# Attention's score banks from four to three, with the freed PSUM bank given to the pieces

**Profiler page.** One profiled execution on the slowest core, in us unless ns is written; L12 is line 12 of the kernel. 1 busy time (PEld: TensorE's weight loads), 2 busy tenths in 40 slices (PEclk: granted clock), 3 DMA queues, 4 the chain that ended last, 5 costly groups with the idle time before them and its releaser, 6 DMA issues.

```text
span 3014.0 us, 54505 instructions; the slowest of 8 cores (2986.1 to 3014.0 us)
## 1 busy us (share of the span) xinstructions
PE 2828.8 (94%) x18834; PEld 1472.6 (49%) x18834; DVE 1418.9 (47%) x2556; ACT 1165.1 (39%) x2081; POOL 149.0 (5%) x136
## 2 busy tenths in 40 slices
PE   2878999999999998999999999999999999999998
PEld 1444433333433344788888744444444444444443
DVE  2663287765949393888877632224112002111205
ACT  3663266667876413777778700003000000000002
POOL 1000000000000000000000001000000000010010
PEclk9999999999999999999999999999999999999999
DMA  8444643443554594133221479794647463563572
GB/s 198 148 154 97 82 72 63 81 80 66 106 102 91 124 180 130 44 73 72 48 37 62 68 147 159 139 160 85 84 70 98 56 98 52 75 84 64 77 112 112
DMA packets 300294, 290.17 MB, mean 96 GB/s; under 512 B 46976, under 2 KB 264064, under 8 KB 293120
## 3 DMA queue, kind: packets, MB, share of 16 engines
q0 software_dynamic: 217280, 147.69, 36.8%
q1 hardware_dynamic: 82752, 138.99, 14.7%
HBM read 384.01 MB, written 50.33 MB: 144 GB/s over the span
## 4 chain that ended last, share of the span: by engine, by line
PE 85%; DMA 5%; issue 4%; DVE 3%; ACT 1%; another core or an unknown queue 1%; DVEq 0%; SPq 0%; POOL 0%; ACTq 0%; POOLq 0%
PE ps L105 47%; PE ps L565 14%; PE ps L598 5%; PE ps L690 4%; PE ps L562 4%; PE ps L678 4%; PE ps L660 4%; PE ps L578 3%; DMA arena<-w_ob 2%; DMA arena<-w_in 2%; DMA arena<-x_all 1%; PE ps L497 1%; ACT arena L937 0%; DVE arena L1106 0%
## 5 line engine op out<-in xcount | busy, mean ns | idle before, releaser
L105 PE MATMUL ps<-arena 128*128 128x512 bf16 (+2 forms) x8832 | 1618.2, 341 | 49.3 <-DMA arena<-w_in 29.4
L105 PEld LDWEIGHTS ps<-arena 128*128 128x128 bf16 x8832 | 781.0, 98 | 840.5 <-issue 77.2
L565 PE MATMUL ps<-arena 128*128 128x512 bf16 x2048 | 467.2, 383 | 3.6 <-DVE arena L1042 1.9
L892 ACT ACTIVATE arena<-ps,arena 128x512 bf16<-128x512 f32 x576 | 362.3, 692 | 186.7 <-PE ps L578 177.4
L1065 DVE TENSOR_SCALAR_CACHE_REDUCE arena<-arena 128x512 bf16<-128x512 f32 (+7 forms) x160 | 418.0, 2612 | 20.1 <-DVE arena L1059 1.3
L937 ACT ACTIVATE arena<-ps 128x512 bf16<-128x512 f32 x576 | 339.0, 599 | 105.0 <-PE ps L678 81.4
L967 ACT ACTIVATE arena<-ps 128x512 f32<-128x512 f32 x88 | 52.5, 597 | 796.3 <-PE ps L105 796.3
L565 PEld LDWEIGHTS ps<-arena 128*128 128x128 bf16 x2048 | 201.5, 99 | 252.2 <-issue 17.1
L1243 DVE TENSOR_TENSOR arena<-ps,arena 128x512 bf16<-128x512 f32 x88 | 60.9, 692 | 542.7 <-PE ps L105 542.7
L1172 DVE TENSOR_TENSOR arena<-arena 128x512 bf16<-128x512 bf16 x576 | 234.0, 419 | 63.3 <-ACT arena L937 46.8
L690 PE MATMUL ps<-arena 128*128 128x129 bf16 x2304 | 229.9, 222 | 12.5 <-DVE arena L1172 10.8
(11 more groups left out here) (133 smaller groups left out, 1604.5 us busy)
## 6 DMA issues: line engine op xcount, KB each, us to landing
arena<-w_in POOLq DMA_DIRECT2D x23, 2048.0 KB, 20.4
arena<-x_all SPq DMA_DIRECT2D x32, 1024.0 KB, 4.9
arena<-w_ff_gate POOLq DMA_DIRECT2D x22, 1024.0 KB, 10.9
arena<-w_ff_up POOLq DMA_DIRECT2D x22, 1024.0 KB, 15.7
arena<-w_ff_down POOLq DMA_DIRECT2D x12, 1536.0 KB, 19.0
g_s<-arena SPq DMA_DIRECT2D x64, 256.0 KB, 4.1
arena<-g_s SPq DMA_DIRECT2D x64, 256.0 KB, 7.5
v_s<-arena SPq DMA_DIRECT2D x32, 256.0 KB, 4.0
```

The lines of the kernel that those rows point to most:

```text
L105: last = pe.matmul(out, lhsT=lhsT(kc), rhs=rhs(kc), start=kc == 0, stop=kc == n - 1)
L565: mm = pe.matmul(ps[6 + u % 2][:, :], lhsT=WF[u // 8 % 2][:, kc, c * 128:(c + 1) * 128], rhs=xnT[:, kc, th * 512:(th + 1) * 512], start=kc ...
L892: act.activation(out=Rs[N % 8], in_=ps[N % 4][:, :], func=AF.Relu, scale=absw[i % 2][:, h:h + 1]).then_inc(a_R, 1)
```

**Old kernel.**

| what | value |
|---|---|
| median of 3 runs | 3023.46 us |
| the profiled execution's own time | 3015.05 us |
| its span on the slowest core | 3014.0 us |
| spans of the 8 cores | 2986.1 to 3014.0 us |
| mean granted clock of the 8 cores | 0.983 to 0.990 |
| TensorE (PE) busy | 2828.8 us, 94% |
| VectorE (DVE) busy | 1418.9 us, 47% |
| ScalarE (ACT) busy | 1165.1 us, 39% |
| attention, first to last `qk` | 1190.1 to 1720.9 us |
| busy in 1400 to 1450 us of it | PE 47.79, DVE 41.26, ACT 38.68 of 50 us |
| busy in 1650 to 1700 us of it | PE 49.99, DVE 34.76, ACT 41.04 of 50 us |

**Computes.**

```python
# branch B, per block of queries (sel: the top-k keys of the indexer)
c_sel = c_kv[sel]
q_lat = jnp.einsum("bthd,chd->bthc", qb, w_uk)
att = jnp.einsum("bthc,btkc->bthk", q_lat, c_sel) * B_HEAD_DIM ** -0.5
p = jax.nn.softmax(jnp.where(valid, att, -jnp.inf), axis=-1)
o_lat = jnp.einsum("bthk,btkc->bthc", p, c_sel)
out = jnp.einsum("bthc,chd->bthd", o_lat, w_uv)
# branch A, per block of 128 positions and channel group
v = layer_norm(v)
sv = jnp.einsum("gpq,bnqgc->bnpgc", w, v) + b_s
y_a = u * sv
# then: h = x + (g_a * (y_a @ w_oa) + g_b * (y_b @ w_ob)) @ w_out, a SwiGLU FFN and a last RMSNorm
```

**Change tried.** The scores take three banks (0 to 2) in place of four, and `qk` is issued two groups ahead of `pv` in place of three. Bank 3 joins 6 and 7: chunks, turned outputs and pieces go round three banks, and each waits for the use three before it. `Es` and `PTs` stay four buffers each, and the order of work on ScalarE and VectorE stays.

```diff
--- before.py
+++ after.py
@@ -252,7 +252,8 @@
 
     HG = [(i, sg) for i in range(8) for sg in range(i + 1)]
     NH, NG = len(HG), 16 * len(HG)
-    AHEAD = 3
+    AHEAD = 2
+    PJ = (3, 6, 7)
 
     def group(G):
         h, n = divmod(G, NH)
@@ -304,18 +305,18 @@
         return {(4 * T + 3) // 3: T for T in range(8)}.get(h)
 
     pj_free = [(a_pj if e % 2 == 0 else v_pj, e // 2 + 1) for e in range(16)] + [(v_B, 1), (v_B, 2)]
-    chunk_bank = {c: 6 + c % 2 for c in range(16)}
+    chunk_bank = {c: PJ[c % 3] for c in range(16)}
     turn_bank, piece_bank = {}, {}
     for G in range(NG + 8):
         f, p, k = half_at(G), pair_at(G), piece_at(G)
         if f is not None and f % 2 == 0:
-            chunk_bank[f // 2] = 6 + len(pj_free) % 2
+            chunk_bank[f // 2] = PJ[len(pj_free) % 3]
             pj_free.append((a_pj if f // 2 % 2 == 0 else v_pj, f // 4 + 1))
         if p is not None:
-            turn_bank[p] = 6 + len(pj_free) % 2
+            turn_bank[p] = PJ[len(pj_free) % 3]
             pj_free.append((a_yb, p + 1))
         if k is not None:
-            piece_bank[k] = 6 + len(pj_free) % 2
+            piece_bank[k] = PJ[len(pj_free) % 3]
             pj_free.append((v_sv, k + 1))
 
 
@@ -625,9 +626,9 @@
         used = Count()
 
         def bank():
-            if used.n >= 2:
-                pe.wait_ge(*pj_free[used.n - 2])
-            b = 6 + used.n % 2
+            if used.n >= 3:
+                pe.wait_ge(*pj_free[used.n - 3])
+            b = PJ[used.n % 3]
             used.up()
             return b
 
@@ -671,11 +672,11 @@
                 pe.wait_ge(a_pj if sg % 2 == 0 else v_pj, 8 * h + sg // 2 + 1)
             if G % NH == 0:
                 pe.wait_ge(d_qT[h % 4], 16 * (h // 4 + 1))
-            if G >= 4:
-                pe.wait_ge(a_E, G - 3)
+            if G >= 3:
+                pe.wait_ge(a_E, G - 2)
             for k in range(4):
                 kt = 4 * sg + k
-                last = pe.matmul(ps[G % 4][:, k * 128:(k + 1) * 128], lhsT=KT[h % 2][:, kt * 128:(kt + 1) * 128], rhs=qT[h % 4][:, i * 128:(i + 1) * 128], start=True, stop=True)
+                last = pe.matmul(ps[G % 3][:, k * 128:(k + 1) * 128], lhsT=KT[h % 2][:, kt * 128:(kt + 1) * 128], rhs=qT[h % 4][:, i * 128:(i + 1) * 128], start=True, stop=True)
             last.then_inc(p_QK, 1)
 
         def pv(G):
@@ -934,7 +935,7 @@
                 act.wait_ge(p_QK, G + 1)
                 if G >= 4:
                     act.wait_ge(v_PT, G - 3)
-                act.activation(out=Es[G % 4], in_=ps[G % 4][:, :], func=AF.Exp, scale=SCALE).then_inc(a_E, 1)
+                act.activation(out=Es[G % 4], in_=ps[G % 3][:, :], func=AF.Exp, scale=SCALE).then_inc(a_E, 1)
             p, c = pair_at(G - 3), chunk_at(G - 3)
             if c is not None and c % 2 == 0:
                 take_chunk(c)
```

**Outcome.** The edit cost 1.2% of the run time.

| | before | after |
|---|---|---|
| undisturbed runs, us | 3017.96 to 3023.66 (4) | 3054.00 to 3061.41 (3) |
| ratio to before | 1 | 1.0116, 95% interval 1.0095 to 1.0137 |
| profiled execution, span of the slowest core, us | 3014.0 | 3053.7 |
| TensorE busy, us (instructions) | 2828.8 (18834) | 2847.8 (18834) |
| attention, first to last `qk`, us | 530.8 | 564.4 |

The change makes the kernel slower by 1.16%, some 35 us. The median of the four timed runs of after is 3122.45 us, because in two of them the cores of one die ran at a lower granted clock than the other's (down to 0.849), as executions of any kernel here sometimes do; they are left out of the ratio, and a fifth run of 3054.00 us is in it. The attention alone grew by 33.6 us, so almost all of the loss is there.

What follows compares the result with a forecast made beforehand. TensorE was taken to set the pace in the attention. New pv waits of 37 us less 13 us saved on the pieces' bank waits made the kernel 24 us slower, at 3047 us, range 3014 to 3085 us.

Steps and rivals of the forecast that it cites:

- That TensorE sets the pace: In the attention TensorE is busy 47.79 of 50 us, one group every 0.90 us; other engines have time left.
- The step on the lead's mechanism: In the attention, pv can begin 1.89 us after its qk; two groups ahead gives 2.02 us, absorbing only about 0.13 us.
- The forecast wait of the second group of each head for the normalised output: At a head's start, the last block's output is normalised after group 1's product, and pv(1) waits for both; no separate size.
- The term for the cost of the lead: New waits of pv in the attention: 0.05 to 0.1 us a group over 576 groups, 30 to 55 us, taken as 37.
- The picture of the queues: On VectorE, a chunk's copy of 0.69 us in 0.47 us free between products delays the next product by 0.22 us.
- The gain: In the attention, the third bank removes nearly all 13.8 us of mixing pieces' waits for a bank: 13 us saved.
- The rival forecast: Attention queueing comes mostly from piece waits and shrinks with them; short lead costs almost nothing, about 3010 us; chance of faster 0.15.

**Why the prediction was right in its direction and its range, and short in both terms.**

The prediction was 3047 us (3014 to 3085); about 3055 us came out.

**The main cause is the lead of two groups in place of three.** With the lead shortened alone and the banks as before, the kernel took about 3083 us (ratio 1.0209, 1.0189 to 1.0230); with the new banks and the lead put back it took about 3001 us (0.9937, 0.9920 to 0.9954); with both changes about 3055 us (1.0116). So the lead costs 63 us with the old banks and 54 us with the new ones, and the third bank for chunks and pieces saves 19 to 28 us. The net is 35 us.

**That TensorE sets the pace** was right. In the four heads without pieces it was busy for 125.33 of 125.40 us before, and the same heads took 135.60 us after. Even there 1.0 us could be won, for with the third bank and a lead of three they took 124.40 us: chunks had waited for their bank in stretches too short for the busy share to show.

**The step on the lead's mechanism** compared two times: 1.89 us that the way from `qk` over exp and mask back to `pv` takes, and 2.02 us that two groups of 0.90 us give it. It held. In no kernel measured here did a `pv` start earlier than 1.87 us after its `qk`, and the most frequent time between the two was 2.94 us before and 2.03 us after. When one half chunk of TensorE's work was moved in between `qk` and `pv`, with banks and work unchanged, the kernel fell to about 3032 us and the four heads to 127.1 us, near the 125.4 us of before. The last head, which has no half chunk, stayed at 27.1 us (27.0 us after the change, 22.8 us before). The forecast wait of the second group of each head for the normalised output is there too: 7.8 us in 15 listed waits.

**The term for the cost of the lead was mis-sized:** 37 us, out of an estimate of 30 to 55 us, where 54 us were measured with the new banks and 63 us with the old ones.

- The sum counted waits of `pv` alone. By the steps between the starts of matmuls, and with the new banks, `pv` waited 23.4 us with a lead of three and 60.6 us with a lead of two: 37.2 us more, the size that was forecast. What it left out is the chunks. The engines that copy them do so behind the exp and product of later groups, so all copies slip by up to one group against TensorE, and the banks come free later: chunks waited 0.3 us for a bank with a lead of three and 14.0 us with a lead of two. With the old banks the chunks' waits rose from 3.1 to 16.8 us and those of the pieces from 18.8 to 37.4 us.
- That `pv` came out at the forecast size is partly luck, because the forecast put much of it on VectorE's copies. Of the 37 us, 9 are at the second group of a head, 6 behind groups without a half chunk, and 5 in the last head, which has no half chunks at all. The forecast took the slot as 0.90 us for every group. Where a group has no half chunk, the two steps behind `qk` give some 0.43 us less than 2.02 us, that is about 1.6 us, where 1.89 us are needed; after such groups `pv` waited 0.18 to 0.28 us in heads 11 to 14. In heads 1 to 10, where a piece fills most of these places, it was 0.06 us or less.

**The picture of the queues was mostly wrong in size.** The prediction let VectorE's copy of 0.69 us push back the next product, and with it `pv`. With the copies cut to 128 of 512 columns on both engines (0.28 and 0.26 us each) the kernel still took about 3043 us: 12 us came back. Of these some 10 us are the chunks' waits for a bank (14.0 us, then 4.0 us), and the waits ahead of `pv` fell by 4 us only (60.6 to 56.7 us). So thinning the copies gave back about a tenth of the 37 us that `pv` had lost, as a net, for a wait that goes in one place can come back in another. Some 17 us of the 37 stand at other groups than those named above; what the other work on ScalarE and VectorE, such as the pieces', has in them was not tried.

**The gain was mis-sized too:** 13 us forecast, 19 us measured with the lead left at three (14 to 24 by the interval). The forecast took the 13.8 us that the waits of TensorE list. By the steps between the starts of matmuls the 32 pieces had waited 18.8 us, and chunks 3.1 us. The list leaves out what lies under the modelled end of the matmul before, (18.8 - 13.8) / 31 waits = 0.16 us each. The third bank, with the lead left at three, took away all of the pieces' 18.8 us and 2.8 us of the chunks', but `pv` then waited 4.7 us more (18.7 to 23.4 us); that makes 16.9 us, and the attention was some 17 us shorter.

Both terms came out too small, by 6 us in the gain and by 17 us in the cost, and the two misses partly cancel. So it is partly luck that the net of 35 us lies only 11 us from the 24 us forecast.

The Trainium skill, in Perfetto Trace Analysis, section Identifying the Most-Contended Engine, says that matmul busy share is a poor measure of the distance to the roofline, and points to the share of peak arithmetic and the busy share of the weight loads instead. This case agrees. In heads 11 to 14 TensorE's busy time rose from 125.33 to 130.61 us for the same work, so its share fell only from 99.9% to 96.3%, while the share of weight loads fell from 108.92 / 125.40 = 87% to 109.71 / 135.60 = 81%, and shows the loss.

**The rival forecast**, that the queueing would vanish with the pieces' waits and the time end near 3010 us, did not come. The pieces' waits did vanish, and `pv` waited 41.9 us more all the same. Nor had the pieces' waits made the queueing: with the third bank and the lead left at three they were gone as well, and `pv` waited 23.4 us, where it had waited 18.7 us before.

**What to carry to other kernels.**

The lead of a software pipeline and the number of its buffers are two settings: a lead of three with three score banks was the fastest of the four combinations here, since a score bank is wanted again only when its exp, its only reader, is done, and the fourth bank is worth more to the chunks and pieces. Before a lead is cut, add up the way back (here 0.54 us from `qk` to the exp, 0.60 us of exp, 0.16 us to the product, 0.43 us of product, and 0.15 us to `pv`) and hold it against the shortest stretch of work in the loop, not the mean one; and see what else is tied to the same group count, such as the copies that free other banks. Where a lead must be short, moving independent work in between producer and consumer buys part of it back (23 of the 54 us here) at no cost in buffers.

**What the runs showed of the hardware.**

- A listed wait of TensorE is short by about 0.16 us, and small waits are not listed: after the change 169 of 576 `pv` were late by more than 0.05 us by the steps between starts, and the profile lists 66, none of them under 0.31 us. So a change that adds many small waits shows as more busy time: 2847.8 us after 2828.8 us, with 18834 matmuls in both.
- The way over three engines is very steady while nothing queues: from the start of `qk` to the start of exp 0.54 us at the median in before and after alike, and from the start of exp to the start of the mask product 0.77 us where nothing queues, the most frequent value in both (0.60 us of it the exp). The whole way from `qk` to `pv` took 1.87 us at the least in each of the six kernels.
- `pv` started at the earliest 0.15 us after its mask product ended, and once, at the second group of a head, 0.25 us after the normalised output.
